# The first 2048 projection columns accumulated by weight rows, and adaLN units moved between later weight units

### Which function is being tuned?

```python
cond = jax.nn.silu(c)
for l in range(DEPTH):                                   # DEPTH = 2
    mod = (cond @ ada_w[l] + ada_b[l])[:, None, :]       # 1024 x 6144 weights a layer
    sh_m, sc_m, g_m, sh_f, sc_f, g_f = jnp.split(mod, N_ADA, axis=-1)
    h = rms_norm(x, mix_pre_g[l]) * (1 + sc_m) + sh_m
    y = hybrid_mixer(h, w_in[l], ...)    # z = h @ w_in: conv, stick-breaking, gated linear attention, gates
    x = x + g_m * rms_norm(y, mix_post_g[l])
    h = rms_norm(x, ffn_pre_g[l]) * (1 + sc_f) + sh_f
    y = swiglu(h, ...) if l % 2 == 0 else moe_swiglu(h, ...)
    x = x + g_f * rms_norm(y, ffn_post_g[l])
```

### What was edited?

The first eight `z` units of layer 0 (2048 columns) are replaced by eight units `zk`, each holding 128 rows of `w_in` and all 2048 columns. They alternate in the stream with the first eight adaLN units. VectorE finishes shift and scale of one chunk, scales that chunk of `x`, writes the low part of the matching `zk` unit and splits the chunk of `h`; TensorE then adds that chunk into all eight PSUM banks (`project_rows`). ScalarE writes the high part of the next `zk` unit before it shifts the next chunk. `x` is loaded first, in halves, and its squares come ahead of the conditioning row. TensorE runs five matmuls before the sums of squares.

The low-rank projection follows `z` unit 8 instead of unit 0. The convolution taps on VectorE start at unit 9 instead of 4 or 6. Of layer 0's other 16 adaLN units nine come behind the `z` units in `ADA_AFTER`, three behind `wo` units, and four among the dense channel mixer's units, ahead of those of layer 1. The later `finish` steps are cut up to match.

```diff
@@ -58,6 +58,8 @@
 Z_UNITS = 18
 G_UNITS = 12
 PAIRS = D_FF // 256
+FIRST = 8
+ADA_AFTER = (9, 21, 22, 23, 24, 25, 26, 28, 29)
 
...
@@ -79,17 +81,23 @@
 
 def plan():
 
-    units = [("ada", 0, 0, k) for k in range(KC)]
+    units = []
+    for k in range(KC):
+        units += [("ada", 0, 0, k), ("zk", 0, k, 0)]
     for layer in range(DEPTH):
-        later = [("ada", 0, g, k) for g in (1, 2) for k in range(KC)] if layer == 0 else []
-        for u in range(Z_UNITS + G_UNITS):
+        later = [("ada", 0, 1, k) for k in range(KC)] + [("ada", 0, 2, k) for k in range(4)]
+        for u in range(FIRST if layer == 0 else 0, Z_UNITS + G_UNITS):
             units.append(("z", layer, u, 0))
-            if later and (u < 9 or u % 2):
+            if layer == 0 and u in ADA_AFTER:
                 units.append(later.pop(0))
         units += [("out", layer, b, h) for b in (1, 0, 2) for h in range(2)]
-        units += [("wo", layer, q, 0) for q in range(4)]
+        for q in range(4):
+            units.append(("wo", layer, q, 0))
+            if layer == 0 and later:
+                units.append(later.pop(0))
         if layer == 0:
-            later = [("ada", 1, g, k) for g in range(3) for k in range(KC)]
+            later = [("ada", 0, 2, k) for k in range(4, KC)]
+            later += [("ada", 1, g, k) for g in range(3) for k in range(KC)]
             for t in range(PAIRS + 1):
                 if t < PAIRS:
                     units += [("gate", 0, t, 0)] + later[:1] + [("up", 0, t, 0)] + later[1:2]
...
 
+def ada_groups(g, k):
+
+    if g == 2:
+        return [16 * g + 8 * (k // 4) + 2 * (k % 4) + j for j in range(2)]
+    return [16 * g + 8 * j + k for j in range(2)]
+
+
...
@@ -125,7 +141,7 @@
 
     slot, freed, last = {}, {}, [-1] * 4
     for w, u in enumerate(W_UNITS):
-        if u[0] == "z" and u[2] < 28:
+        if u[0] == "zk" or u[0] == "z" and u[2] < 28:
             own = (0, 1, 2)
             if u[2] == 0:
                 last[2] = w - 1
...
@@ -308,19 +324,20 @@
 
         SCATTER = (bank[2], bank[3], bank[7], bank[4])
         FB = Z + O
-        ADA_TURN = (3, 6, 9)
...
@@ -421,12 +448,13 @@
                 sp.wait_ge(raw_taken, value)
                 sp.dma_start(raw[:, n % RAW, :], src).then_inc(loaded[n % RAW], 16)
 
+            for half in range(2):
+                c = KC // 2 * half
+                sp.dma_start(x[:, c:c + KC // 2, :], x_t[:, c:c + KC // 2, :]).then_inc(x_loaded[half], 16)
+            sp.dma_start(cond[0], c_row.to_broadcast([P, D])).then_inc(cond_loaded, 16)
             sp.dma_start(ar[:, C_VEC:C_VEC + N_VEC], vecs).then_inc(vec_loaded, 16)
-            sp.dma_start(cond[0], c_row.to_broadcast([P, D])).then_inc(cond_loaded, 16)
             for n in range(RAW):
                 sp.dma_start(raw[:, n, :], stream[n]).then_inc(loaded[n], 16)
-                if n == 1:
-                    sp.dma_start(x, x_t).then_inc(x_loaded, 16)
             rounds = (N_UNITS - RAW) // RAW
             with sp.Fori(0, rounds) as r:
                 for s in range(RAW):
...
@@ -743,26 +779,41 @@
                 act.wait_ge(consumed, w - SPLIT)
                 act.activation(expert_hi[s], raw[:, slot, :], ACT.Copy).then_inc(hi_written, 1)
 
-            act.wait_ge(vec_loaded, 16)
+            act.preload_act_table(ACT.Silu)
+            act.wait_ge(consts, 5)
+            square_x(0)
             act.wait_ge(cond_loaded, 16)
             act.activation(cond[0], cond[0], ACT.Silu).then_inc(cond_ready, 1)
             root_ahead()
-            act.wait_ge(consts, 5)
-            act.wait_ge(x_loaded, 16)
-            norm_x(0)
+            norm()
+            act.wait_ge(vec_loaded, 16)
+            write_hi(("zk", 0, 0, 0))
+            for k in range(KC):
+                shift_chunk(0, SH_M, 1, k)
+                if k + 1 < KC:
+                    write_hi(("zk", 0, k + 1, 0))
             for layer in range(DEPTH):
                 units = mixer_units(layer)
-                for i in range(len(units)):
+                if layer == 0:
+                    hook(layer, 1)
+                    write_hi(units[FIRST])
+                    for i in (0, 2, 4, 5, 6, 7):
+                        evacuate(layer, i, units[i])
+                        if i == 2:
+                            hook(layer, 6)
+                for i in range(0 if layer else FIRST, len(units)):
                     if i == LATE:
                         hook(layer, i)
                     if layer and i == 1:
                         dense_norm()
                     for j in ahead(i, len(units)):
                         write_hi(units[j])
-                    if i >= LAG:
+                    if i - LAG >= (0 if layer else FIRST):
                         evacuate(layer, i - LAG, units[i - LAG])
                     if i != LATE:
                         hook(layer, i)
+                    if layer == 0 and i == FIRST + 1:
+                        hook(layer, 2)
                 if layer == 0:
                     for i, u in enumerate(FFN_UNITS):
...
@@ -875,59 +926,86 @@
                 _, layer, g, k = u
                 n = POS[u]
                 dve.wait_ge(loaded[n % RAW], 16 * (n // RAW + 1))
-                if layer:
+                row = 0 if u in ADA_EARLY else 1
+                if row:
                     dve.wait_ge(cond_ready, 2)
-                for j in range(2):
+                for j, m in enumerate(ada_groups(g, k)):
                     w = raw[:, n % RAW, D * j:D * j + D]
-                    at = C_MOD + 80 * layer + 16 * g + 8 * j + k
-                    ins = dve.scalar_tensor_tensor(w, w, 1.0, cond[layer], ALU.mult, ALU.mult,
+                    at = C_MOD + 80 * layer + m
+                    ins = dve.scalar_tensor_tensor(w, w, 1.0, cond[row], ALU.mult, ALU.mult,
                                                    accum_out=ar[:, at:at + 1])
                 ins.then_inc(raw_taken, 1)
...
+            def finish_mixer_in(layer, k):
+
+                if k is None:
+                    dve.wait_ge(raw_taken, POS["ada", layer, 0, KC - 1] + 1)
+                    add_bias(layer, 0, 16)
+                    link(dve.scalar_tensor_tensor(mod(layer, A_M), mod(layer, SC_M), 1.0,
+                                                  vec(layer, "mix_pre_g"), ALU.add, ALU.mult))
+                    return
+                dve.wait_ge(raw_taken, POS["ada", layer, 0, k] + 1)
+                pair = ar[:, C_MOD + 80 * layer:C_MOD + 80 * layer + 16].rearrange("p (a b) -> p a b", a=2)[:, :, k]
+                bias = vec(layer, "ada_b")[:, 0:16].rearrange("p (a b) -> p a b", a=2)[:, :, k]
+                link(dve.tensor_tensor(pair, pair, bias, ALU.add))
+                link(dve.scalar_tensor_tensor(mod(layer, A_M)[:, k:k + 1], mod(layer, SC_M)[:, k:k + 1], 1.0,
+                                              vec(layer, "mix_pre_g")[:, k:k + 1], ALU.add, ALU.mult))
...
+            def scale_chunk(layer, a, c):
+                dve.scalar_tensor_tensor(hf[:, c, :], x[:, c, :], mod(layer, a)[:, c:c + 1], rs,
+                                         ALU.mult, ALU.mult).then_inc(h_scaled, 1)
+
+            def split_chunk(count, c):
+                dve.wait_ge(h_ready, KC * (count - 1) + c + 1)
+                dve.tensor_tensor(h_lo[:, c, :], hf[:, c, :], f32(h_hi[:, c, :]),
+                                  ALU.subtract).then_inc(h_split, 1)
...
-                        first = (4, 4, 6)[c]
+                        first = (4, 4, 6)[c] if layer else FIRST + 1
...
-                if layer == 0 and i == 12:
-                    finish_mods(0, 1)
-                if layer == 0 and i == 24:
-                    finish_mods(0, 2)
...
+                if i == FIRST + 1:
+                    dve.wait_ge(lr_ready, layer + 1)
+                if (4 if layer else FIRST + 1) <= i < 26:
                     taps(layer, i)
                 if i == 26:
...
@@ -1131,19 +1207,25 @@
                         assert v == u
                         write_lo(u)
                         return
-                    if v == first_group:
-                        reciprocal_rms()
-
-            first_group = ("ada", 0, 0, KC - 2)
+            dve.wait_ge(vec_loaded, 16)
+            for k in range(KC):
+                add_ada(next(order))
+                if k == 0:
+                    inverse_root()
+                finish_mixer_in(0, k)
+                scale_chunk(0, A_M, k)
+                take(("zk", 0, k, 0))
+                split_chunk(1, k)
 
             for layer in range(DEPTH):
                 units = mixer_units(layer)
-                for i in range(len(units)):
+                if layer == 0:
+                    take(units[FIRST])
+                    for h in range(2):
+                        glu(layer, h)
+                for i in range(0 if layer else FIRST, len(units)):
                     if i == 1 and layer:
                         norm_out(y, 0, P_F, 2 * layer, FB)
```

(147 more changed lines are left out.)

### What did one profiled run look like?

The page is one execution under the profiler, slowest core; times in us unless marked ns, Lnnn a source line. Parts: engine busy times, 40 slices in busy tenths (PEclk is TensorE's granted clock), DMA queues, the critical chain, the costliest instruction groups (busy, mean ns, idle before and its releaser), DMA issues.

```text
span 1860.1 us, 28693 instructions
## 1 busy us (share of the span) xinstructions
PE 1783.5 (96%) x10848; PEld 1578.4 (85%) x10849; DVE 1537.3 (83%) x1434; ACT 1133.0 (61%) x954; POOL 190.6 (10%) x156
## 2 busy tenths in 40 slices
PE   2999999899999999988999999999999999999997
PEld 2999998799979999977888888888888888888886
DVE  6998866999557667767889898898898988988986
ACT  3444564533354554655767767767777677777774
POOL 0396001000005900000000000000000000000000
PEclk8999999999999999998999999999999999999999
DMA  9865544699635333443998989989999899898992
GB/s 379 355 237 193 176 137 164 240 383 368 238 116 182 137 136 137 159 155 136 378 371 331 369 339 369 378 329 367 362 349 372 331 375 376 330 371 343 353 373 104
DMA packets 72521, 525.30 MB, mean 282 GB/s; under 512 B 8112, under 2 KB 8240, under 8 KB 8704
## 3 DMA queue, kind: packets, MB, share of 16 engines
q1 hardware_dynamic: 72288, 524.03, 74.5%
q0 software_dynamic: 160, 0.23, 0.0%
HBM read 523.17 MB, written 1.05 MB: 282 GB/s over the span
## 4 chain that ended last, share of the span: by engine, by line
PE 55%; DVE 2%; ACT 0%; issue 0%; DVEq 0%; ACTq 0%
PE bank L1634 33%; PE bank L1649 16%; PE bank L1669 2%; PE bank L1659 1%; PE bank L1371 1%; PE bank L1342 1%; PE bank L1689 0%; PE bank L1690 0%; DVE arena L935 0%; DVE arena L939 0%; DVE arena L1058 0%; DVE arena L921 0%; DVE w_lo L870 0%; DVE arena L1050 0%; ACT w_hi L534 0%
## 5 line engine op out<-in xcount | busy, mean ns | idle before, releaser
L1119 DVE TENSOR_TENSOR w_lo<-raw,w_hi 128x2048 fp32r<-128x2048 f32 x224 | 510.1, 2292 | 86.3 <-ACT w_hi L744 86.3
L744 ACT ACTIVATE w_hi<-raw 128x2048 fp32r<-128x2048 f32 x224 | 428.6, 1917 | 98.9 <-PE bank L1649 70.4
L1371 PE MATMUL bank<-acts,w_hi 128*128 128x256 f32 x2080 | 373.1, 283 | 33.8 <-DVE acts L925 23.3
L1371 PEld LDWEIGHTS bank<-acts,w_hi 128*128 128x128 f32 x2080 | 320.9, 191 | 39.3 <-issue 26.8
L1634 PE MATMUL bank<-acts 128*128 128x512 f32 x1248 | 304.3, 393 | 0.0
L1634 PE MATMUL bank<-w_hi,acts 128*128 128x512 f32 x960 | 297.3, 391 | 1.5 <-DVE acts L1263 1.5
L1371 PE MATMUL bank<-acts,w_lo 128*128 128x256 f32 x1040 | 292.3, 281 | 0.0
L1119 DVE TENSOR_TENSOR acts<-raw,acts 128x2048 fp32r<-128x2048 f32 x112 | 256.2, 2288 | 20.3 <-ACT acts L744 20.2
L1634 PEld LDWEIGHTS bank<-acts 128*128 128x128 f32 x1248 | 231.3, 188 | 46.7
L744 ACT ACTIVATE acts<-raw 128x2048 fp32r<-128x2048 f32 x112 | 215.1, 1921 | 72.4 <-PE bank L1634 69.9
L1649 PE MATMUL bank<-w_hi,acts 128*128 128x512 f32 x832 | 256.1, 389 | 0.0
(11 more groups left out here) (236 smaller groups left out, 2127.7 us busy)
## 6 DMA issues: line engine op xcount, KB each, us to landing
raw<-in_experts SPq DMA_DIRECT2D x336, 1024.0 KB, 5.7
raw<-in_stream SPq DMA_DIRECT2D x161, 1024.0 KB, 6.1
arena<-in_x_t SPq DMA_DIRECT2D x1, 1024.0 KB, 12.0
out_t<-arena SPq DMA_DIRECT2D x2, 512.0 KB, 2.6
arena<-in_c_row SPq DMA_DIRECT2D x1, 512.0 KB, 4.9
arena<-in_vecs SPq DMA_DIRECT2D x1, 224.0 KB, 2.5
arena<-in_glr_w POOLq DMA_DIRECT2D x2, 64.0 KB, 4.3
arena<-in_a POOLq DMA_DIRECT2D x2, 32.0 KB, 4.5
```

What stands on the lines that cost most here:

```text
L744: act.activation(expert_hi[s], raw[:, slot, :], ACT.Copy).then_inc(hi_written, 1)
L1119: dve.tensor_tensor(expert_lo[s], raw[:, slot, :], f32(expert_hi[s]), ALU.subtract).then_inc(raw_taken, 1)
L1371: mm = pe.matmul(out[:, c, :], w[:, 256 * k + P * c:256 * k + P * c + P], (hi if high else lo)[:, k, :], start=(k == 0 and n == 0 and c == 0),
```

### How long did it take before?

| What | Value |
|---|---|
| Time, median of three runs | 1860.21 us (1860.17 to 1861.7) |
| Profiled execution, its own time | 1862.08 us |
| Its span in the trace | 1860.1 us |
| TensorE busy | 1783.5 us, 96% |
| VectorE busy | 1537.3 us, 83% |
| ScalarE busy | 1133.0 us, 61% |
| First of 40 slices (46.5 us each): TensorE, VectorE, DMA busy in tenths | 2, 6, 9 |
| Mean granted TensorE clock | 0.988 |

### What happened to the run time?

Change in run time: -0.34%.

| | Before | After |
|---|---|---|
| Median | 1860.63 us (6 runs, 1859.62 to 1861.7) | 1854.73 us (6 runs, 1851.65 to 1856.71) |
| Ratio to before | | 0.9966, 95% interval 0.9954 to 0.9977 |
| Profiled execution: span | 1860.1 us | 1854.9 us |

The account below looks back on a forecast made before the run. TensorE was taken as bound at the start by waiting for VectorE, then busy almost throughout. 1860.2 - 23 (front and a later wait) + 9 (6 behind units 21 to 26, 3 later) gave about 1846 us, between 1837 and 1856 us.

Parts of the forecast that it names:

- The front: Start of layer 0: projections run while adaLN units arrive, ending at 66.5 us; 21 us gained, plus a 2.1 us wait.
- The price behind units 21 to 26: Projection units 21 to 26, each with an adaLN unit of 2.4 us and denser taps: 6 us of TensorE waits.
- The price at units 28, 29 and the output units: adaLN units placed behind projection units 28, 29 and the output weights: 3 us given back.
- The dense channel mixer: Layer 0's dense channel mixer, where TensorE leads: absorbs four more adaLN units, no cost added.
- The rival: Unit 21 to output weights: VectorE bounds all, eleven adaLN units delay TensorE 27 us, about 1864 us; chance of slower 0.04.

Follow-up runs that it names:

- the second pair of runs: Six spare matmuls between unit 25 and the state wait, layer 0, against the changed kernel: 1852.34 us; beside it the changed kernel unedited: 1854.11 us.

### Why was the prediction wrong on the size of the gain?

The main cause of the measured outcome: the new order starts TensorE's projections 22 us earlier, and then overfills VectorE in front of the linear attention's state sums, so that TensorE stands still for 6.9 us and runs on at half clock. With five adaLN units taken out of that stretch (four of them ahead of the state sums) the kernel took 1842.8 us, with 24 convolution taps taken out of it instead 1840.9 us, against 1854.7 us for the change as it is and 1860.6 us before it.

**The front: right, with a larger gain than forecast.** The forecast had the first chunk at 18.5 us, 6.0 us a chunk set by VectorE, and the last chunk's end at 66.5 us. Measured in the profiled execution were 18.61 us, 5.74 us (VectorE's splits at 18.04, 23.78 and 29.52 us) and 65.25 us. It counted 23 us: 21 us for the front, and 2 us for a wait on VectorE at 104.6 us in the kernel before, which did vanish. TensorE's lead, by which it comes to the same matmul earlier than in the kernel before, was 25.9 us from the first attention scores to the linear attention's log decays (24.5 to 25.1 us in the traces of the other runs). Part of the difference is the clock: behind that wait the kernel before ran at 0.50 for about 3.4 us, and this went with it. At the decays on VectorE the lead was 23.0 us. That this is the forecast's figure is luck, as about 3 us had been lost again by then, to an adaLN unit and two more taps in VectorE's queue.

**The price behind units 21 to 26: the step that failed.** The forecast said that the adaLN units and taps behind units 21 to 26 would cost TensorE 6 us of waits, a figure that it did not work out from VectorE's time per unit. Between the log decays and the row sums of the linear attention the lead fell by 15.6 us, and moving five adaLN units out of that stretch gave back 11.3 to 12.0 us of the kernel's time. Two terms were wrong. One is the wait, 10.2 us instead of 6: so much of the lead is gone at the matmuls that read the states, in this trace and in a second one of the same kernel. TensorE waited there for VectorE 1.56 us at 180.35 us, 1.61 us at 191.08 us and 6.91 us at 211.75 us. With the five adaLN units moved away the lead fell by 1.0 us up to this point, with the 24 taps moved away by 0.8 us. VectorE's timeline in the changed kernel shows its queue:

```profile
201.03 1.21 DVE L935 SCALAR_TENSOR_TENSOR raw<-raw,arena 128x1024 f32<-128x1024 f32 x1
...
203.32 2.27 DVE L921 TENSOR_TENSOR acts<-raw,acts 128x2048 fp32r<-128x2048 f32 x1
205.53 2.45 DVE L1050 SCALAR_TENSOR_TENSOR arena<-arena 128x256 f32<-128x256 f32 x6
207.90 0.67 DVE L1095 COPY arena<-bank 128x512 f32<-128x512 f32 x1
208.61 3.03 DVE L1100 SCALAR_TENSOR_TENSOR arena<-arena,bank 128x128 f32<-128x128 f32 x8
```

TensorE had finished what these state sums read at 199.2 us. The sums (L1095 and L1100) start only at 207.90 us, behind an adaLN unit (L935, two sums from 201.03 us), the low part of unit 26 (L921) and six taps (L1050). VectorE has hardly any idle time from 175.7 to 211.6 us. Each of the units 22 to 25 costs it about 7 us there (two sums 2.3, low part 2.2, six taps 2.4), where TensorE spends 5.65 us on a unit. Before the change those four units carried no adaLN unit and 19 taps instead of 24, and TensorE waited 0.86 us for the states. The Trainium skill, "TensorE: Matmul & The Clock Gate", in its table of specifications, calls VectorE's instruction queue a strict FIFO (first in, first out). The trace agrees: the inputs were there 8.7 us before the sums ran.

The other term is TensorE's clock, which the forecast left out and so put at nothing. TensorE stopped at 204.84 us. Its granted clock in the changed kernel:

```profile
206.00:208.00 2.00, 0.00 (x0) 1.00 1.03 426
208.00:210.00 2.00, 0.00 (x0) 0.91 0.99 377
210.00:212.00 2.00, 0.25 (x1) 0.50 0.19 78
...
220.00:222.00 2.00, 2.00 (x11) 0.50 0.57 233
222.00:224.00 2.00, 2.00 (x14) 0.68 0.03 12
```

The clock fell to 0.50 (1.2 GHz of 2.4) at about 209.6 us and stayed there until about 223.3 us, though TensorE worked again from 211.75 us. Four matmuls on the states took 1.17 to 1.23 us, where they took 0.66 to 0.71 us before, and unit 26 took 7.29 us where a unit takes 5.9. That is 5.4 us of the lead in this execution and 6.0 us in the second one. With six spare matmuls ahead of the wait the clock stayed at 1.00 and nothing of the lead was lost between the state matmuls and their row sums, but the medians fell by only 1.8 to 1.9 us (the kernel was then 7.7 to 8.1 us faster than before the change), so less of it reaches the kernel's time than these traces show at that place. The Trainium skill, "TensorE: Matmul & The Clock Gate", section "HAM oscillation — how this bites in real kernels", warns that idle gaps between matmuls bring the array back to its slower clock. The trace agrees, with 0.50 behind the 6.9 us wait.

**The price at units 28, 29 and the output units: nearly right.** The forecast was 3 us. The lead falls by 4.2 us there in this trace and by 2.4 us in the second one of the same kernel, and with these five adaLN units moved ahead of unit 19 the kernel took 1849.9 us, 4.2 to 4.8 us less than with them in place; part of that may be the clock behind the states, which came back sooner in that execution. The 4.2 us are not waits alone: the output unit that starts at 297.53 us, behind a wait of 2.08 us, took 7.2 us, where the same unit took 5.6 us before the change. The granted clock was 0.50 from about 298.3 to 301.6 us, and 1.00 before the change.

**The dense channel mixer: right as far as the traces show.** The forecast was that it absorbs four more adaLN units at no cost. The lead fell from 6.2 us at the mixer's end to 5.2 us at the end of the span. In this trace the difference lies in its first unit, which took 8.4 us, with the clock at 0.50 up to 339.3 us, where it took 7.3 us, with a shorter such stretch, before the change. In the second trace of the changed kernel the clock was at 1.00 there, the unit took 6.3 us, and the lead did not fall (6.3 us at the mixer's end, 6.7 us at the end of the span). No run moved these four units.

**The rival did not come.** It had VectorE delay TensorE by all eleven late adaLN units, 27 us, for a slower kernel. The loss between the log decays and the mixer's end was 19.7 us, part of it the half clock, and less than the lead of 25.9 us.

### What carries over to other kernels?

When work is moved off a crowded start, price its new place in the queue of the engine that will do it: add up that engine's time per unit there and compare it with the pace of the engine that waits, not with the average load of a long window. Look for the one result in that queue that the other engine needs next, as an engine in program order hands over the whole backlog as one wait. Here about 10 us of VectorE work in the wrong four units undid more than half of a 25.9 us lead, and either of two kinds of work moved earlier brought most of it back. A wait can also cost more than its length, so look at the granted clock behind it and give it a term of its own.

### What did the runs show of the hardware that was not expected?

- A short wait can cost the clock too. With five adaLN units moved, TensorE waited 2.11 us for the states, started again at 203.66 us, and the mean granted clock of 200 to 210 us was still 0.83. Before the change a wait of 0.86 us at the same place left the clock at 1.00. The length of the wait alone does not tell: in the changed kernel the clock stayed at 1.00 behind a wait of 2.32 us at 288.74 us, and with the six spare matmuls behind one of 1.95 us for the states.
- The clock came back after very different times of work. Behind waits of 6.91, 7.11 and 7.12 us, in three executions with the same instructions at that place, it returned about 11.5, 12.8 and 5.5 us after TensorE had started again.
- Such a fall does not reach the end in full: in the second pair of runs the spare matmuls saved 5.7 us by unit 29, 3.6 us by the row sums at the mixer's end, and 3.4 us in the span. Most of the difference is one output unit: it took 7.3 us with the spare matmuls, with the clock at 0.50 for a part of it, and 5.6 us without them at full clock.
